# A hybrid pooling and attention layer: keys and values projected head by head, attention behind each head, GpSimd out of the weight splits

### What is the reference?

```python
def hybrid_layer(x, norm_g, w_in, merge_bias, pool_w, pool_scale, q_norm_g, k_norm_g, cmp_pe, cmp_w1, cmp_b1, cmp_w2, w_pool_up, w_nsa_up, w_out):
    B, T, _ = x.shape
    h = rms_norm(x, norm_g)
    proj = h @ w_in
    pool_u, pool_z, q, nsa_z, kc, vc, ks, vs, kw, vw, nsa_g, merge_g = jnp.split(proj, split_points(), axis=-1)
    pool_out = pool_mixer(pool_u, pool_w, pool_scale) * jax.nn.silu(pool_z)
    heads = lambda a: a.reshape(B, T, N_KV_HEADS, HEAD_DIM)
    q = rms_norm(q.reshape(B, T, N_Q_HEADS, HEAD_DIM), q_norm_g)
    comp = jax.vmap(compress, in_axes=(0, None, None, None, None))
    kc = rms_norm(comp(heads(kc), cmp_pe[0], cmp_w1[0], cmp_b1[0], cmp_w2[0]), k_norm_g[0])
    vc = comp(heads(vc), cmp_pe[1], cmp_w1[1], cmp_b1[1], cmp_w2[1])
    ks = rms_norm(heads(ks), k_norm_g[1])
    kw = rms_norm(heads(kw), k_norm_g[2])
    gates = nsa_g.reshape(B, T, N_Q_HEADS, N_NSA_BRANCHES)
    o = jax.vmap(nsa_sequence)(q, kc, vc, ks, heads(vs), kw, heads(vw), gates)
    nsa_out = o * jax.nn.silu(nsa_z)
    gm = jax.nn.sigmoid(merge_g.reshape(B, T, N_MERGE, D_MODEL) + merge_bias)
    y = gm[:, :, 0] * (pool_out @ w_pool_up) + gm[:, :, 1] * (nsa_out @ w_nsa_up)
    return x + (y.astype(x.dtype) @ w_out)
```

### What was edited?

The key/value tiles now ride on every second chunk of the merge, query and gate blocks, so that they end near chunk 423. Keys and values of the compression come first as before; behind them each of the four blocks of 512 columns holds both keys and both values of one head (`kvh`, two buffers). The two pairs of a head start 24 and 52 chunks behind its block, with more chunks between the steps. The compressed branch of all pairs is computed once, ahead of the first pair, and masked per pair. The distance bias moves from GpSimd to ScalarE, the low part of the heads to VectorE, and VectorE splits whole chunks everywhere. The pooling mix now stands right before `pool_up`, and the sigmoids of the merge gates are taken in two batches.

```diff
-KV_EVERY, KV_PLACES = 5, (0, 2)
-B_Q, B_NZ, B_PZ, B_PW, B_PUP, B_NUP, B_OUT, BLOCKS = 0, 2, 4, 12, 18, 22, 26, 28
-B_US = [7, 9]
-MERGES = [6, 8, 10, 11, 14, 15, 16, 17]
+B_Q, B_NZ, B_PZ, B_PW, B_PUP, B_NUP, B_OUT, BLOCKS = 0, 2, 4, 16, 18, 22, 26, 28
+B_US = [11, 13]
+MERGES = [6, 7, 8, 9, 10, 12, 14, 15]
...
-    for b in range(B_PZ + 2):
+    for b in range(B_PZ + 1):
         chunks += block("own", b, KT)
     chunks += [Chunk("compress", None, i, None, None, WIDTH, False, False) for i in range(8)]
-    chunks += block("own", MERGES[0], KT)
+    for b in [B_PZ + 1] + MERGES[:5]:
+        chunks += block("own", b, KT)
     for i in range(2):
-        chunks += beside(block("pool_in", B_US[i], KT), block("own", MERGES[1 + i], KT))
-    chunks += block("own", MERGES[3], KT)
+        chunks += beside(block("pool_in", B_US[i], KT), block("own", MERGES[5 + i], KT))
+    chunks += block("own", MERGES[7], KT)
     for i in range(2):
         chunks += block("pool", B_PW + i, 4)
-    for b in MERGES[4:]:
-        chunks += block("own", b, KT)
...
-    light, tile = 0, 0
+    own = 0
     for c, k in enumerate(chunks):
-        if k.kind in ("own", "pool_in"):
-            if light % KV_EVERY in KV_PLACES and tile < KV_BLOCKS * KT:
+        if k.kind == "own":
+            tile = own // 2
+            if own % 2 and tile < KV_BLOCKS * KT:
                 k = k._replace(kv=tile // KT, kv_kt=tile % KT, width=PAIR)
-                tile += 1
             if k.block == B_GATES:
                 k = k._replace(width=k.width + GATES)
             chunks[c] = k
-            light += 1
+            own += 1
...
-Q_SS, Q_MS = 20, 23
-CMP_TURN = 14
+Q_SS = (20, 12)
+CMP_TURN = 17
 X_PIECES = 8
 XK = KT // X_PIECES
 SS_AT = 25
 K_SQ, K_SUM, K_NORM, K_TURN = 6, 8, 12, 14
 
-ATT_AT = [KV_END[KV_BLOCKS - 1] + 4 + 13 * i for i in range(PAIRS)]
-ADD_BIAS, MAX, EXP, WEIGHT, SCALE, PROB_TURN, PROB_COPY, VALUES, HEADS, HEADS_HI = 3, 4, 5, 7, 8, 8, 10, 10, 12, 13
-
-SHARED = list(range(ATT_AT[0], ATT_AT[-1] + 16))
-POOL_COLS = 224
+CMP_QK, CMP_BIAS, CMP_EXP, CMP_WEIGHT, CMP_TURNED, CMP_COPY = (CMP_AT + n for n in (28, 31, 48, 51, 57, 60))
+
+
+ATT_AT = [KV_END[2 + i // 2] + 24 + 28 * (i % 2) for i in range(PAIRS)]
+PAIR_BIAS, ADD_BIAS, EXP, WEIGHT, SCALE, PROB_TURN, PROB_COPY, VALUES, HEADS, HEADS_HI, HEADS_LO = (
+    -3, 3, 6, 9, 12, 13, 16, 18, 21, 24, 26)
+GATE_SIG = [ATT_AT[-1] + EXP + 4, END[MERGES[-1]] + USE_HI]
...
-    kv = sized("kv", [P, 4, TT, KVW])
+    kvh = sized("kvh", [P, 2, TT, 4 * HD])
...
-    KVBANK, SCORE, ATT, TURNED, SIDE = 4, 4, 5, 6, 7
+    KVBANK, TURNED, SIDE = 4, 6, 7
...
-            pool.wait_ge(kms_done, 1)
-            power(k_rs[:], k_ss[:]).then_inc(krs_done, 1)
-            pool.wait_ge(kms_done, 2)
-            power(k_rs[:], k_ss[:]).then_inc(krs_done, 1)
-            pool.wait_ge(tab_landed, 16)
-
-            def pair_bias(i):
-
-                if i:
-                    pool.wait_ge(biased, 2 * i)
-                g.tensor_scalar(bias[:], tab[:, C_DIST:C_DIST + T + NC], tab[:, C_SLOPE + i:C_SLOPE + i + 1], None,
-                                ALU.mult).then_inc(scaled, 1)
-
-            def heads_lo(i):
-                pool.wait_ge(nsa_hi, i + 1)
-                g.tensor_tensor(nsa[:, 2 * i:2 * i + 2, :, 1], o_t[:].rearrange("p (h t) -> p h t", h=2),
-                                up(nsa[:, 2 * i:2 * i + 2, :, 0]), ALU.subtract).then_inc(nsa_lo, 1)
-
-            pair_bias(0)
-            for c in range(ATT_AT[0], ATT_AT[-1] + 2 * HEADS_HI):
-                for i in range(PAIRS):
-                    if i and c == ATT_AT[i] - 3:
-                        pair_bias(i)
-                    if c == ATT_AT[i] + HEADS_HI + 1:
-                        heads_lo(i)
-                if c in SHARED:
-                    pool.wait_ge(hi_done, SPLITS[c])
-                    raw_cols, hi_cols = last_columns(RAW_AT, c), last_columns(HI_AT, c)
-                    g.tensor_tensor(w_lo[:, raw_cols], raw[:, raw_cols], up(w_hi[:, hi_cols]), ALU.subtract).then_inc(
-                        pool_split, 1)
+            for j in range(KVH):
+                pool.wait_ge(kms_done, j + 1)
+                power(k_rs[:], k_ss[:]).then_inc(krs_done, 1)
 
...
+            def gate_sigmoid(which):
+
+                se.wait_ge(turn_read, MERGES[4 * which + 3] + 1)
+                for half in range(2):
+                    sl = gate[:, which, half * KT // 2:(half + 1) * KT // 2, :]
+                    a.activation(sl, sl, ACT.Sigmoid).then_inc(m_gate, 1)
...
+            def pair_bias(i):
+                se.wait_ge(tab_landed, 16)
                 if i:
+                    se.wait_ge(biased, i)
+                a.activation(bias[:], tab[:, C_DIST:C_DIST + T], ACT.Copy,
+                             scale=tab[:, C_SLOPE + i:C_SLOPE + i + 1]).then_inc(scaled, 1)
+
...
-                cols = CHUNKS[c].width - (POOL_COLS if c in SHARED else 0)
-                raw_cols, hi_cols = (slice(places[c], places[c] + cols) for places in (RAW_AT, HI_AT))
-                v.tensor_tensor(w_lo[:, raw_cols], raw[:, raw_cols], up(w_hi[:, hi_cols]), ALU.subtract).then_inc(
-                    split_done, 1)
+                v.tensor_tensor(w_lo[:, raw_place(c)], raw[:, raw_place(c)], up(w_hi[:, hi_place(c)]),
+                                ALU.subtract).then_inc(split_done, 1)
...
+            def cmp_bias():
+
+                dve.wait_ge(tab_landed, 16)
+                slopes = tab[:, C_SLOPE:C_SLOPE + PAIRS].unsqueeze(2).to_broadcast([P, PAIRS, NC])
+                dist = tab[:, C_DISTC:C_DISTC + NC].unsqueeze(1).to_broadcast([P, PAIRS, NC])
+                v.tensor_tensor(bias_cmp[:], dist, slopes, ALU.mult).then_inc(cmp_step, 1)
+                dve.wait_ge(cmp_scores, 1)
+                dve.wait_ge(q_rstd, 2)
+                v.tensor_tensor(s_cmp[:], ps[:, SIDE, 0:PAIRS * NC].rearrange("p (i n) -> p i n", n=NC),
+                                q_rs[:].unsqueeze(2).to_broadcast([P, PAIRS, NC]), ALU.mult).then_inc(cmp_step, 1)
+                dve.wait_ge(cmp_step, 2)
+                v.tensor_tensor(s_cmp[:], s_cmp[:], bias_cmp[:], ALU.add).then_inc(cmp_step, 1)
+                dve.wait_ge(cmp_step, 3)
+                v.tensor_reduce(cmp_max[:], s_cmp[:], AX.X, ALU.max, negate=True).then_inc(cmp_step, 1)
+                dve.wait_ge(cmp_step, 4)
+                v.tensor_tensor(s_cmp[:], s_cmp[:], cmp_max[:].unsqueeze(2).to_broadcast([P, PAIRS, NC]),
+                                ALU.add).then_inc(cmp_step, 1)
+
...
             def bias_scores(i):
                 dve.wait_ge(scores_done, i + 1)
                 if i:
                     dve.wait_ge(probt_psum, i)
                 dve.wait_ge(scaled, i + 1)
-                dve.wait_ge(q_rstd, 2)
-                norm = q_rs[:, i:i + 1]
-                v.scalar_tensor_tensor(s[:], ps[:, SCORE, :].rearrange("p (b t) -> p b t", b=2), norm,
-                                       bias[:, 0:T].unsqueeze(1).to_broadcast([P, 2, T]), ALU.mult,
+                v.scalar_tensor_tensor(s[:], ps[:, SIDE, :].rearrange("p (b t) -> p b t", b=2), q_rs[:, i:i + 1],
+                                       bias[:].unsqueeze(1).to_broadcast([P, 2, T]), ALU.mult,
                                        ALU.add).then_inc(biased, 1)
-                v.scalar_tensor_tensor(s_cmp[:], ps[:, ATT, 0:NC], norm, bias[:, T:T + NC], ALU.mult,
-                                       ALU.add).then_inc(biased, 1)
-
-            def row_max(i):
-                dve.wait_ge(biased, 2 * i + 2)
-                v.tensor_reduce(neg_max[:, 0:2], s[:], AX.X, ALU.max, negate=True)
-                v.tensor_reduce(neg_max[:, 2:3], s_cmp[:], AX.X, ALU.max, negate=True).then_inc(head_max, 1)
-
-            def scale_compressed(i):
+                dve.wait_ge(biased, i + 1)
+                v.tensor_reduce(neg_max[:], s[:], AX.X, ALU.max, negate=True).then_inc(head_max, 1)
+
+            def weigh(i):
                 dve.wait_ge(exp_done, i + 1)
                 v.reciprocal(inv[:], sums[:]).then_inc(inv_done, 1)
                 dve.wait_ge(inv_done, i + 1)
-                v.tensor_tensor(wgt[:], inv[:], gates[:, i, :], ALU.mult).then_inc(wgt_done, 1)
-                dve.wait_ge(wgt_done, i + 1)
-                v.tensor_scalar(s_cmp[:], s_cmp[:], wgt[:, 2:3], None, ALU.mult).then_inc(probs_ready, 1)
+                v.tensor_tensor(wgt[:], inv[:], gates[:, i, 0:2], ALU.mult).then_inc(wgt_done, 1)
+
+            def mask_compressed(i):
+                if i:
+                    dve.wait_ge(pv_done, i)
+                v.tensor_scalar(prob_cm[:], prob_ct[:], tab[:, C_PAIR + i:C_PAIR + i + 1], None, ALU.mult).then_inc(
+                    cmp_masked, 1)
...
-                if c in SHARED:
-                    pe.wait_ge(pool_split, SHARED.index(c) + 1)
...
+                if c == CMP_QK:
+                    pe.wait_ge(turn_read, 2)
+                    pe.wait_ge(kct_ready, 1)
```

(170 more changed lines are left out.)

122 lines of the change are left out of this document (61 added, 61 removed).

### Where does the old version spend its time?

The page is one execution under the profiler, slowest core; times in us unless marked ns, Lnnn a source line. Parts: engine busy times, 40 slices in busy tenths (PEclk is TensorE's granted clock), DMA queues, the critical chain, the costliest instruction groups (busy, mean ns, idle before and its releaser), DMA issues.

```text
span 1366.1 us, 13825 instructions; the slowest of 8 cores (1348.2 to 1366.1 us)
## 1 busy us (share of the span) xinstructions
PE 1175.3 (86%) x4999; PEld 875.4 (64%) x4999; DVE 1054.7 (77%) x917; ACT 897.8 (66%) x911; POOL 197.2 (14%) x150
## 2 busy tenths in 40 slices
PE   2799889898989899999999898888888888888777
PEld 2577667676768676767667676666656556655544
DVE  6977777777775778777777788777787877788887
ACT  4557667666664666676666676766676766677665
POOL 6500000000000000000000001000077777300000
PEclk9699999999999999999999999999999999899999
DMA  8689999999999999999999999999998988799997
GB/s 289 223 282 333 334 325 337 322 325 333 323 339 323 336 331 314 343 335 317 334 336 335 337 340 319 325 321 318 328 342 301 309 302 287 261 334 334 330 334 258
DMA packets 105860, 435.43 MB, mean 319 GB/s; under 512 B 11760, under 2 KB 12224, under 8 KB 105792
## 3 DMA queue, kind: packets, MB, share of 16 engines
q1 hardware_dynamic: 105792, 434.54, 95.5%
HBM read 433.97 MB, written 0.52 MB: 318 GB/s over the span
## 4 chain that ended last, share of the span: by engine, by line
DMA 34%; PE 32%; DVE 18%; ACT 11%; issue 3%; POOL 2%; ACTq 0%; SPq 0%; DVEq 0%
DMA raw<-weights 29%; PE ps L986 14%; DVE w_lo L675 14%; PE ps L1000 10%; ACT w_hi L493 9%; DMA raw<-w_out 5%; PE ps L973 3%; DVE act L681 2%; PE ps L1022 2%; POOL w_lo L475 1%; PE ps L935 1%; POOL bias L457 1%; PE ps L1158 1%; DMA vec<-small 0%; ACT s L581 0%
## 5 line engine op out<-in xcount | busy, mean ns | idle before, releaser
L675 DVE TENSOR_TENSOR w_lo<-raw,w_hi 128x1024 fp32r<-128x1024 f32 (+4 forms) x711 | 952.8, 1372 | 261.8 <-ACT w_hi L493 257.6
L493 ACT ACTIVATE w_hi<-raw 128x1024 fp32r<-128x1024 f32 (+3 forms) x711 | 814.8, 1172 | 351.6 <-DMA raw<-weights 279.2
L986 PE MATMUL ps<-w_hi,act 128*128 128x512 f32 x896 | 305.7, 423 | 121.2 <-DVE w_lo L675 112.6
L986 PE MATMUL ps<-w_lo,act 128*128 128x512 f32 x896 | 288.5, 404 | 0.0
L986 PEld LDWEIGHTS ps<-w_hi,act 128*128 128x128 f32 x896 | 159.5, 194 | 199.4 <-DVE w_lo L675 156.1
L1000 PE MATMUL ps<-w_hi,act 128*128 128x512 f32 x768 | 250.8, 408 | 0.0
L986 PEld LDWEIGHTS ps<-w_lo,act 128*128 128x128 f32 x896 | 172.8, 193 | 42.0
L1000 PEld LDWEIGHTS ps<-w_hi,act 128*128 128x128 f32 x768 | 154.0, 202 | 32.6
L1000 PE MATMUL ps<-w_lo,act 128*128 128x512 f32 x384 | 156.0, 406 | 0.0
L475 POOL TENSOR_TENSOR w_lo<-raw,w_hi 128x224 fp32r<-128x224 f32 x107 | 123.1, 1171 | 183.9 <-ACT w_hi L493 183.1
L1000 PEld LDWEIGHTS ps<-w_lo,act 128*128 128x128 f32 x384 | 77.5, 202 | 15.8
(11 more groups left out here) (155 smaller groups left out, 718.9 us busy)
## 6 DMA issues: line engine op xcount, KB each, us to landing
raw<-weights SPq DMA_DIRECT2D x445, 512.0 KB, 8.6
raw<-weights SPq DMA_DIRECT2D x179, 768.0 KB, 8.2
raw<-w_out SPq DMA_DIRECT2D x64, 512.0 KB, 11.9
raw<-weights SPq DMA_DIRECT2D x13, 792.0 KB, 7.8
raw<-weights SPq DMA_DIRECT2D x19, 536.0 KB, 8.4
x<-x_t SPq DMA_DIRECT2D x8, 512.0 KB, 10.4
res<-x_res SPq DMA_DIRECT2D x1, 512.0 KB, 7.3
tab<-table SPq DMA_DIRECT2D x1, 332.5 KB, 8.2
```

Of the source, the lines that this page charges most:

```text
L493: a.activation(w_hi[:, hi_place(c)], raw[:, raw_place(c)], ACT.Copy).then_inc(hi_done, 1)
L675: v.tensor_tensor(w_lo[:, raw_cols], raw[:, raw_cols], up(w_hi[:, hi_cols]), ALU.subtract).then_inc(split_done, 1)
L986: m = mm(ps[:, bank + n, :], st, w[:, n * BANK:(n + 1) * BANK], start=(k.first and part == 0), stop=(k.last and part == 1))
```

### How fast was the old version?

| | before |
|---|---|
| time, median of 3 runs | 1383.17 us (1382.55 to 1392.38) |
| span of the profiled execution (slowest core) | 1366.1 us |
| spans of the eight cores | 1348.2 to 1366.1 us |
| moved by DMA | 435.43 MB, mean 319 GB/s |
| TensorE / VectorE / ScalarE / GpSimd busy | 86% / 77% / 66% / 14% |

### What happened to the run time?

The kernel now needs 1.0% less time.

The changed kernel took 1370.71 us (median of 11 runs, 1365.93 to 1376.74) against 1387.44 us for the kernel before, measured anew beside it (1379.03 to 1408.86): a ratio of 0.9896, 95% interval 0.9874 to 0.9919, about 1% faster.

A forecast was written before the change was run, and what follows sets the result against it. Transfers were taken to bound most of the kernel, at 330 GB/s. From 1383 us, 20 us won in the attention stretch and 4 us added at the handover gave 1367 us, range 1359 to 1380.

The forecast's parts named there:

- the attention stretch: One of three stretches below 330 GB/s: 310 GB/s for 80 us and 280 for 100 us, the one the change acts on.
- Only the attention stretch could be won: Bytes unchanged, so only stretches below 330 GB/s can be won; of start, attention and tail, the change acts on attention.
- The loss: Transfers lost in the attention stretch: 4.8 + 15.2 = 20 us, all expected back.
- Both GpSimd's share and the tight spacing: Attention stretch: shared splits add an engine to wait for; pairs 13 chunks apart let engines catch each other, 28 should not.
- the sharing as a cost by itself: Attention stretch: sharing splits with GpSimd saved VectorE 0.09 us a chunk but gave TensorE one more engine to wait for.
- TensorE would hold with denser keys and values: Key/value stretch: 7 matmuls per 1280 columns against 7.4 per 1229 where 330 GB/s was kept, so TensorE should hold.
- The handover from the pooling mix to the first up-projection: Start of `pool_up`: an estimated 6 us before its first matmul, about 2 us of sigmoids nearby, partly hidden; charged 4 us.
- Both terms: The 20 us won in the attention stretch and the 4 us charged for the handover to `pool_up`.
- The strongest way to slower: In-order engines keep attention's 20 us of waits, the denser stretch loses 1% of some 800 us, handover 4 us: 1395 us; slower 0.11.

### Why was the prediction right, and where a step of it missed?

Forecast: 1367 us, from 1359 to 1380, and over 1% faster as the likeliest case; measured 1370.71 us and a ratio of 0.9896. By the paired runs the change gave 14.4 us (1.04% of 1387.44); 16 us were forecast. The interval of the ratio, 0.9874 to 0.9919, has 0.99 inside it, so that it was over 1% and not just under is not resolved.

**The main cause.** GpSimd's part in the weight splits, together with the distance bias that it computed between them for the attention, held TensorE up in the attention stretch. With GpSimd taken out of the splits and nothing else changed, the kernel took 1367.72 us against 1382.56 us (ratio 0.9895), all of the gain, and the stretch went from 303 to 328 GB/s. With its share kept and both side jobs on other engines the ratio was 0.9924; with only the low part of the heads moved, 0.9980. So most of it hangs on GpSimd doing both, and of the side jobs mostly on the bias, which was not moved by itself: for each pair of heads 13 splits, a bias and a low part are 17.8 us of work and 1.35 us of waits in the 20.7 us that the pair's 13 chunks of weights take to arrive. A bias between two splits made a split late, TensorE came late to the matmuls with the pair's values, and ScalarE and VectorE stood behind it: ScalarE waited 18.5 us at that step from 980 to 1180 us, and 3.6 us with GpSimd out of the splits. What is left between 0.9924 and 0.9895 lies inside the intervals; the transfers lost against the stretch ahead, 5.4 us with the share alone beside the attention and none without it, suggest a small cost of the share itself, from one execution each.

**Only the attention stretch could be won, because the bytes stay the same.** This held. Outside it the rates moved from 331.3 to 329.0 GB/s (100 to 980 us) and from 263 to 260 at the start (on the slowest core); the first is within what executions of unchanged code differ by, since the kernel before with only GpSimd's share removed ran its first 980 us, which that edit does not touch, at 326.6. The loss was put at 20 us from the slowest core; over eight cores, taken from the GB/s of 980 to 1180 us against those of 100 to 980 us in the same execution, it was 16.9 us (the slowest core's 280 GB/s from 1100 to 1200 us was the lowest of the eight, whose mean was 292). That is one term that was set too high.

**Both GpSimd's share and the tight spacing were named as causes.** Here the step missed: the spacing was credited with a part that it does not have. With the old tight steps back in the changed kernel the ratio was 0.9892. With the old spacing and the old place, and GpSimd out of the splits, it was 0.9895. Once GpSimd is out of the splits, neither spreading the pairs nor moving them to an earlier place brings anything that can be measured; that was most of the change. The prediction also read the sharing as a cost by itself, 0.09 us a chunk saved against one more engine to wait for; put back at its old chunks, where no attention runs any more, it costs nothing measurable (0.9906), although TensorE waits for GpSimd 22.3 us. So moving the attention, with its bias off GpSimd, is a cure too, as this run shows, and taking GpSimd out of the splits is the smaller one. What the prediction left out was GpSimd's other work: no row of its working held the bias, 1.81 us for each pair.

**TensorE would hold with denser keys and values.** It did: 331 GB/s from 500 to 700 us, where there were 330.

**The handover from the pooling mix to the first up-projection was charged at 4 us.** TensorE waited 9.7 us at once for the pooled tile, where 6 us were estimated. Moving the mix one block ahead gave back 4.6 us of transfers in that stretch, so the loads already under way hid the rest; in the measured time it could not be told from zero (0.9892 with an interval of 0.4% to each side). But the 4 us were to cover the sigmoids of the merge gates too, taken in two batches. Beside the first of them TensorE waited 3.65 us, and 980 to 1000 us lost another 1.9 us of transfers; no run tells whether the sigmoids did that. The changed kernel lost 6.3 us from 980 to 1180 us in all.

**The sum came out partly by luck.** Both terms missed to the same side: in the two traced executions the stretch gained 16.9 - 6.3 = 10.6 us of transfers, not 16. The timed runs gave 14.4 us, and since the traced execution of the kernel before was over 10 us quicker than any of its timed ones, no run shows where the other 4 us come from.

**The strongest way to slower,** that attention's waits come from engines that work in order and would move along, did not happen. The waits were passed from engine to engine by that order, but they began at GpSimd: with it out of the splits and the attention left as it was, the stretch ran at 328 GB/s.

Why sharing gives so little is in the pairs of splits. Three lines of the timeline of the kernel before:

```profile
1090.39 0.99 DVE L675 TENSOR_TENSOR w_lo<-raw,w_hi 128x800 fp32r<-128x800 f32 x1 [0.72 <-ACT w_hi L493]
1090.43 1.47 POOL L475 TENSOR_TENSOR w_lo<-raw,w_hi 128x224 fp32r<-128x224 f32 x1 [3.19 <-ACT w_hi L493]
...
1092.16 2.09 POOL L475 TENSOR_TENSOR w_lo<-raw,w_hi 128x224 fp32r<-128x224 f32 x2 [0.26 <-ACT w_hi L493]
```

GpSimd starts 0.04 us behind VectorE and needs 1.47 us; the shortest of its 106 splits took 0.65 us and the median 1.41. The 14 of the 106 that had no split of VectorE beside them took 0.65 to 0.66 us. VectorE's 800 columns took 0.99 us here and 1.16 us on average in the stretch, and 1024 columns without GpSimd beside it 1.22 us: the share saves VectorE 0.06 us a chunk. The two engines spend most of the split one behind the other, and the shared split is done 1.51 us after it began, later than VectorE alone would have it. The Trainium skill, page "SBUF — State Buffer", section "SBUF: two separate sides", says that a VectorE operation with two SBUF inputs and a GpSimd operation that reads SBUF take the shared ports as an exclusive lock. By that, the trace agrees roughly: GpSimd's split ends 0.52 us behind the end of VectorE's, and 0.65 us is the shortest that it took at all.

### What carries over to other kernels?

An engine that takes a share of a per-chunk step must be counted with everything else in its queue: here 1.34 us of the 1.59 us of a chunk was harmless by itself, and 1.17 us was not where a job of 1.8 us and one of 0.8 us for every 13 chunks stood in the same queue. Before a stream is reordered to relieve a stretch, try the one-line edit that takes the helper out; here it gave the whole gain of the far larger rewrite. And judge a stretch by its rate against the stretch ahead of it in the same execution, as whole executions differed by more than the change is worth.

### What did the runs show of the hardware that was not expected?

The same GpSimd split of 128 x 224 columns took 0.65 us with no split of VectorE beside it and up to 1.48 us with one, and the bias of 128 x 272 took 1.81 us on GpSimd where ScalarE does 128 x 256 of it in 0.49 us in the changed kernel.

After TensorE's wait of 9.7 us at the handover, the granted clock on core 3, the slowest, was 0.60 of full speed (1.2 and 2.4 GHz mixed) from 1050 to 1060 us, and 0.76 over the 100 us from 1100 on; the transfers there ran at 328 GB/s all the same, so no cost of the lower clock shows in them. Two of the eight cores did this, cores 2 and 3 (0.83 and 0.82 over 980 to 1180 us); the other six had the same wait of 9.7 us and stayed at 0.95 to 0.97.
